# Norm sums and step gate sums in three bf16 parts, and the running maximum on every partition

### What does this kernel compute?

```python
def rmsnorm(x, g):
    xf = x.astype(jnp.float32)
    y = xf * lax.rsqrt(jnp.mean(xf * xf, axis=-1, keepdims=True) + EPS)
    return (y * g.astype(jnp.float32)).astype(x.dtype)
...
    b = jnp.cumsum(lf, axis=-1)
    dmat = jnp.where(causal, b[..., :, None] - b[..., None, :] + li[..., None, :], -jnp.inf)
    inter = b + m[..., None]
    m_t = jnp.maximum(inter, jnp.max(dmat, axis=-1))
...
    h = rmsnorm(x, g_norm1) * (1 + sc1) + sh1
    z = h @ w_in
    log_f = jax.nn.log_sigmoid(gates[..., M_HEADS:])
    h_m, attn, state = mixers(mq, mk, mv, log_i, log_f, aq, ak, av, sinks)
    x = x + ga1 * mix
    h2 = rmsnorm(x, g_norm2) * (1 + sc2) + sh2
    u = jnp.square(jax.nn.relu(h2 @ w_up))
    x = x + ga2 * (u @ w_down)
```

### What was edited?

The fp32 operand of each norm sum and of the blocks' gate sums is split on VectorE into three bf16 parts whose sum is the operand (round, subtract, round, subtract). The sums are then bf16 matmuls of the three parts: three accumulated passes for a norm, and one pass over 12 columns, added up after it by a reduction, for the gates. The running maximum is held on all 128 partitions; the block's maximum is spread by a transposition of a broadcast column. The prefix tiles' sums are as they were. Several small tiles now share storage: the parts of the norm sums lie in Pm[3] and mixB.

```diff
             def n1(i_, T):
                 e.wait_ge(S("d_r1"), i_ + 1)
                 pb = ring(("n1", i_), "a_rs1", 2 * i_ + 1)
-                e.matmul(pb[:, 0:T], lhsT=ones_f[:, :], rhs=rs1[:, 0:T], start=True, stop=True).then_inc(S("p_n1"), 1)
+                for s in range(3):
+                    i = e.matmul(pb[:, 0:T], lhsT=ones_b[:, :], rhs=rb1[:, s, 0:T], start=(s == 0), stop=(s == 2))
+                i.then_inc(S("p_n1"), 1)
...
             def gates_a(k):
                 T = Tk(k)
-                e.wait_ge(S("a_g"), 2 * k + 2)
-                pb = ring(("gt", k), "d_gt", 10 * k + 10)
-                e.matmul(pb[0:T, 0:4], lhsT=maskT[0:T, 0:T], rhs=lf[0:T, 0, :], start=True, stop=True)
-                e.matmul(pb[0:4, 4:5], lhsT=lf[0:T, 0, :], rhs=ones_f[0:T, 0:1], start=True, stop=True).then_inc(S("p_nf"), 1)
+                e.wait_ge(S("d_gt"), 12 * k + 5)
+                pb = ring(("gt", k), "d_gt", 12 * k + 10)
+                e.matmul(pb[0:T, 0:12], lhsT=maskb[0:T, 0:T], rhs=L3[0:T, :, :], start=True, stop=True)
+                e.matmul(pb[:, 12:24], lhsT=ones_b[0:T, :], rhs=L3[0:T, :, :], start=True, stop=True).then_inc(S("p_nf"), 1)
 
             def gates_b(k):
                 T = Tk(k)
-                e.wait_ge(S("d_gt"), 10 * k + 3)
-                e.transpose(out=bank(place[("gt", k)])[0:4, 128:128 + T], in_=A12[0:T, 0:4], identity=ident_f[0:T, 0:T]).then_inc(S("p_at"), 1)
+                e.wait_ge(S("d_gt"), 12 * k + 8)
+                e.transpose(out=bank(place[("gt", k)])[:, 128:128 + T], in_=GA[0:T, :], identity=ident_f[0:T, 0:T]).then_inc(S("p_at"), 1)
 
             def gates_c(k):
-                e.wait_ge(S("d_gt"), 10 * k + 8)
-                e.matmul(bank(place[("gt", k)])[:, 256:264], lhsT=ones_f[0:4, :], rhs=RH[:, :], start=True, stop=True).then_inc(S("p_mb"), 1)
+                e.wait_ge(S("d_gt"), 12 * k + 9)
+                e.transpose(out=bank(place[("gt", k)])[:, 256:384], in_=BM[:, 0:1].to_broadcast([128, 128]), identity=ident_f[:, :]).then_inc(S("p_mb"), 1)
...
+            def split(dst, src, sem, done):
+                n = nsp[sem]
+                nsp[sem] = n + 3
+                cp(dst[0], src, sem)
+                e.wait_ge(S(sem), n + 1)
+                tt(src, src, dst[0], ALU.subtract, sem)
+                e.wait_ge(S(sem), n + 2)
+                cp(dst[1], src, sem)
+                e.wait_ge(S(sem), n + 3)
+                tt(dst[2], src, dst[1], ALU.subtract, done)
...
+            def gates_s(k):
+                T = Tk(k)
+                e.wait_ge(S("a_g"), 2 * k + 2)
+                cp(L3[0:T, 0, :], lf[0:T, 0, :], "d_gt")
+                e.wait_ge(S("d_gt"), 12 * k + 2)
+                tt(lr[0:T, :], lf[0:T, 0, :], L3[0:T, 0, :], ALU.subtract, "d_gt")
+                e.wait_ge(S("d_gt"), 12 * k + 3)
+                cp(L3[0:T, 1, :], lr[0:T, :], "d_gt")
+                e.wait_ge(S("d_gt"), 12 * k + 4)
+                tt(L3[0:T, 2, :], lr[0:T, :], L3[0:T, 1, :], ALU.subtract, "d_gt")
...
             def gates_m(k):
...
-                red(bm[:, :], g[0:4, 128:128 + T], ALU.max, "d_gt")
-                e.wait_ge(S("d_gt"), 10 * k + 4)
-                tt(M4[:, :], bm[:, :], m[:, :], ALU.max, "d_gt")
-                e.wait_ge(S("d_gt"), 10 * k + 5)
-                ts(RH[:, 0:4], ident_f[0:4, 0:4], M4[:, 0:1], ALU.mult, "d_gt")
-                ts(RH[:, 4:8], ident_f[0:4, 0:4], m[:, 0:1], ALU.mult, "d_gt")
-                e.wait_ge(S("d_gt"), 10 * k + 7)
-                tt(m[:, :], M4[:, :], g[0:4, 4:5], ALU.subtract, "d_gt")
+                red(BM[0:4, :], bank(place[("gt", k)])[0:4, 128:128 + T], ALU.max, "d_gt")
...
...
                     h2(k - 1)
                 ffn(k, 12)
                 if k < NBLK:
+                    gates_s(k + 1)
                     gates_nf(k + 1)
```

More of the change, by code:

```diff
@@ L24 @@
 CST = (("cT", 16), ("ident", 128), ("maskT", 128), ("flag", 1), ("b_adaT", 48), ("gn1T", 8), ("gn2T", 8), ("bg", 8), ("gq", 1), ("gk", 1),
-       ("gkt", 128), ("sinks", 8), ("gmo", 4), ("stm", 1), ("stnT", 4), ("w_g", 64))
+       ("gkt", 128), ("sinks", 8), ("gmo", 4), ("stm", 4), ("stnT", 4), ("w_g", 64))
 NCST = sum(n for _, n in CST)
@@ L54, in build_program @@
     okp_d = dout("okp", [128, 128]); ovp_d = dout("ovp", [128, 128]); oCp_d = dout("oCp", [4, 128, 128])
-    onp_d = dout("onp", [128, 4]); omp_d = dout("omp", [4, 1])
+    onp_d = dout("onp", [128, 4]); omp_d = dout("omp", [1, 4])
     oks_d = dout("oks", [128, 128]); ovs_d = dout("ovs", [128, 128]); oCs_d = dout("oCs", [4, 128, 128])
-    ons_d = dout("ons", [128, 4]); oms_d = dout("oms", [4, 1])
+    ons_d = dout("ons", [128, 4]); oms_d = dout("oms", [1, 4])
     wup_s = nc.dram_tensor("wup_s", [8, 128, KC, 512], BF16, kind="Internal").ap()
@@ L80, in build_program @@
         cT = C["cT"].rearrange("p (k r) -> p k r", r=2)
-        muS = C["stm"][0:4, :]
         wg = sb("wg", [128, KC, 8], BF16)
@@ L84, in build_program @@
         ones_f = sb("ones_f", [128, 128], F32)
+        ones_b = sb("ones_b", [128, 128], BF16); maskb = sb("maskb", [128, 128], BF16)
         tblA = sb("tblA", [128, 2, 512], BF16); tblB = sb("tblB", [128, 2, 512], BF16)
@@ L101, in build_program @@
         ChatS = uT[:, 28:31, :].rearrange("p a b -> p (a b)").bitcast(F32)[:, 0:516].rearrange("p (h v) -> p h v", v=129)
+        vf0 = uT[:, 28:31, :].rearrange("p a b -> p (a b)").bitcast(F32)[:, 520:648]
         knS = uT[0:TS, 31, 0:256].bitcast(F32)
@@ L107, in build_program @@
         rs1 = sb("rs1", [128, 128], F32); rs2 = sb("rs2", [128, 128], F32)
+        wr_ = C["w_g"]
+        sta, st2, st3 = wr_[:, 0:8], wr_[:, 8:24], wr_[:, 24:32]
+        lr, MR, TOT = wr_[:, 32:36], wr_[:, 36:40], wr_[:, 40:44]
+        L3 = wr_[:, 44:50].bitcast(BF16).rearrange("p (s h) -> p s h", h=4)
+        GA = sb("GA", [128, 128], F32)
+        A12, MB, RH = GA[:, 96:128], GA[:, 80:88], GA[0:4, 88:96]
+        mu, M4, bm = GA[0:4, 77:78], GA[0:4, 78:79], GA[0:4, 79:80]
+        BM = sb("BM", [128, 1], F32)
         qT = sb("qT", [128, 4, 128], BF16); kT = sb("kT", [128, 4, 128], BF16)
@@ L112, in build_program @@
         knb = sb("knb", [128, 2, 2, 64], BF16)
-        knf = sb("knf", [128, 128], F32); vf = sb("vf", [128, 128], F32)
+        knf = sb("knf", [128, 128], F32)
         vsw = [sb("vsw%d" % i, [128, 2, 65], BF16) for i in range(5)]
@@ L121, in build_program @@
         Pm = [PmA[:, i, :] for i in range(4)]
+        rb1 = Pm[3][:, 0:384].rearrange("p (s t) -> p s t", t=128)
+        rb2 = mixB[:, 0:384].rearrange("p (s t) -> p s t", t=128)
+        vf = xb[1][:, 0, :]
         mixT = PmA[:, 0:2, :].rearrange("p a b -> p (a b)").rearrange("p (c t) -> p c t", t=128)
         gz = sb("gz", [128, 4, 8], F32); lf = sb("lf", [128, 4, 4], F32)
-        A12 = sb("A12", [128, 32], F32); G = sb("G", [128, 20], F32)
+        G = sb("G", [128, 20], F32)
         E = [sb("E%d" % i, [128, 20], F32) for i in range(2)]
-        MB = sb("MB", [128, 8], F32)
-        bm = sb("bm", [4, 1], F32); M4 = sb("M4", [4, 1], F32); RH = sb("RH", [4, 8], F32)
-        mu = sb("mu", [4, 1], F32)
         sqp = [sqf[:, :], wout[:, 0:2, :].rearrange("p a b -> p (a b)").bitcast(F32)]
         rsp = [PmA[:, 2 * i:2 * i + 2, :].rearrange("p a b -> p (a b)").bitcast(F32) for i in range(2)]
-        sta = sb("sta", [128, 8], F32); st2 = sb("st2", [128, 16], F32); st3 = sb("st3", [128, 8], F32)
         NCONST = 1
@@ L159, in chat_of, with mu_to @@
             return ChatS if k == 0 else Chat[:, :, :]
-        def mu_of(k):
-            return muS if k == 0 else mu
+        def mu_to(k):
+            return C["stm"] if k == 0 else GA[:, 8:12]
         def ffn_list():
@@ L254, in n2 @@
                 pb = ring(("n2", k), "a_rs2", 2 * k + 1)
-                e.matmul(pb[:, 0:T], lhsT=ones_f[:, :], rhs=rs2[:, 0:T], start=True, stop=True).then_inc(S("p_n2"), 1)
+                for s in range(3):
+                    i = e.matmul(pb[:, 0:T], lhsT=ones_b[:, :], rhs=rb2[:, s, 0:T], start=(s == 0), stop=(s == 2))
+                i.then_inc(S("p_n2"), 1)
             def n1p(t):
@@ L342, in gates_a, with mu_rep @@
                 T = Tk(k)
-                e.wait_ge(S("a_g"), 2 * k + 2)
-                pb = ring(("gt", k), "d_gt", 10 * k + 10)
-                e.matmul(pb[0:T, 0:4], lhsT=maskT[0:T, 0:T], rhs=lf[0:T, 0, :], start=True, stop=True)
-                e.matmul(pb[0:4, 4:5], lhsT=lf[0:T, 0, :], rhs=ones_f[0:T, 0:1], start=True, stop=True).then_inc(S("p_nf"), 1)
+                e.wait_ge(S("d_gt"), 12 * k + 5)
+                pb = ring(("gt", k), "d_gt", 12 * k + 10)
+                e.matmul(pb[0:T, 0:12], lhsT=maskb[0:T, 0:T], rhs=L3[0:T, :, :], start=True, stop=True)
+                e.matmul(pb[:, 12:24], lhsT=ones_b[0:T, :], rhs=L3[0:T, :, :], start=True, stop=True).then_inc(S("p_nf"), 1)
             def gates_b(k):
                 T = Tk(k)
-                e.wait_ge(S("d_gt"), 10 * k + 3)
```

(84 more changed lines are left out.)

### What did one profiled run look like?

How to read it: one execution, slowest core, us unless ns; L and a number is a source line. 1 busy time by engine, 2 the same in 40 slices (tenths; PEclk the granted TensorE clock), 3 DMA queues, 4 the chain that set the end, 5 groups by cost and what they waited for, 6 DMA issues and landing times.

```text
span 1847.6 us, 38417 instructions; the slowest of 8 cores (1839.0 to 1847.6 us)
## 1 busy us (share of the span) xinstructions
PE 1692.1 (92%) x13446; PEld 981.6 (53%) x13649; DVE 971.5 (53%) x2637; ACT 817.6 (44%) x1532; POOL 96.5 (5%) x180
## 2 busy tenths in 40 slices
PE   1689968787999999999999999999999999999997
PEld 0345535665555555555555555555555555555443
DVE  4267565765555565555555555555555555543210
ACT  4568534544543354345434543454345433442210
POOL 2110011100000000000000000000000000000000
PEclk9999987788999999999999999999999999999998
DMA  9899685896223422342234223422342234224543
GB/s 193 187 204 219 152 140 178 156 223 194 104 107 128 169 103 103 127 165 103 102 128 164 101 106 127 165 103 103 127 170 104 104 126 160 92 92 143 183 154 122
DMA packets 49545, 260.09 MB, mean 141 GB/s; under 512 B 5712, under 2 KB 9712, under 8 KB 25680
## 3 DMA queue, kind: packets, MB, share of 16 engines
q1 hardware_dynamic: 25872, 172.79, 26.9%
q0 software_dynamic: 23488, 84.84, 20.4%
HBM read 260.99 MB, written 34.48 MB: 160 GB/s over the span
## 4 chain that ended last, share of the span: by engine, by line
PE 78%; DMA 7%; DVE 5%; issue 4%; ACT 4%; POOL 1%; DVEq 0%; ACTq 0%; POOLq 0%; SPq 0%
PE psp L461 22%; PE psp L483 22%; PE psp L235 13%; PE psp L317 6%; PE psp L445 6%; DMA sb_h2T<-w_ada 2%; DMA wdn_s<-sb_fs 2%; DMA wdn_s<-sb_uT 2%; ACT sb_uT L615 1%; PE psp L413 1%; PE psp L435 1%; PE psp L425 1%; DVE sb_hT L948 1%; ACT sb_PmA L615 1%; ACT sb_Eo L615 1%
## 5 line engine op out<-in xcount | busy, mean ns | idle before, releaser
L461 PE MATMUL psp<-sb_h2T,sb_fs 128*128 128x512 bf16 x1972 | 463.7, 380 | 7.3 <-DMA sb_fs<-wup_s 3.0
L483 PE MATMUL psp<-sb_uT,sb_fs 128*128 128x512 bf16 x1975 | 461.0, 379 | 4.0 <-issue 0.2
L461 PEld LDWEIGHTS psp<-sb_h2T,sb_fs 128*128 128x128 bf16 x2048 | 193.2, 98 | 204.0 <-issue 5.4
L483 PEld LDWEIGHTS psp<-sb_uT,sb_fs 128*128 128x128 bf16 x2048 | 193.4, 98 | 201.2
L615 ACT ACTIVATE sb_uT<-psp 128x512 bf16<-128x512 f32 x288 | 172.1, 597 | 248.8 <-PE psp L461 235.6
L953 DVE SCALAR_TENSOR_TENSOR sb_xr<-psp,sb_modT,sb_xr 128x128 f32<-128x128 f32 (+1 forms) x320 | 119.9, 425 | 276.5 <-PE psp L445 148.7
L235 PE MATMUL psp<-sb_win,sb_hT 128*128 128x512 bf16 (+3 forms) x1018 | 230.6, 367 | 3.7 <-issue 1.4
L943 DVE TENSOR_TENSOR sb_uT<-sb_uT 128x512 bf16<-128x512 bf16 x256 | 108.2, 423 | 212.8 <-ACT sb_uT L615 212.5
L235 PEld LDWEIGHTS psp<-sb_win,sb_hT 128*128 128x128 bf16 (+1 forms) x1056 | 105.3, 101 | 107.3 <-issue 11.3
L615 ACT ACTIVATE sb_sq<-sb_xr 128x1024 f32<-128x1024 f32 x48 | 99.0, 2062 | 117.1 <-DVE sb_rs L963 90.1
L317 PE MATMUL psp<-sb_hT,sb_win 128*128 128x128 bf16 (+1 forms) x2112 | 128.1, 219 | 0.7 <-DVE sb_G L943 0.5
(11 more groups left out here) (214 smaller groups left out, 1765.3 us busy)
## 6 DMA issues: line engine op xcount, KB each, us to landing
sb_fs<-wup_s SPq DMA_DIRECT2D x64, 1024.0 KB, 4.8
sb_fs<-wdn_s SPq DMA_DIRECT2D x64, 1024.0 KB, 5.1
sb_xr<-xp SPq DMA_DIRECT2D x8, 2048.0 KB, 13.9
sb_xb<-xmb SPq DMA_DIRECT2D x32, 512.0 KB, 6.5
ym<-sb_xr POOLq DMA_DIRECT2D x64, 256.0 KB, 4.4
sb_xr<-xm POOLq DMA_DIRECT2D x12, 1024.0 KB, 7.4
sb_fs<-w_ada POOLq DMA_DIRECT2D x24, 256.0 KB, 21.6
sb_h2T<-w_ada POOLq DMA_DIRECT2D x24, 256.0 KB, 27.1
```

Of the source, the lines that this page charges most:

```text
L461: i = e.matmul(pb, lhsT=fs[q % 2][:, kc, (s % 4) * 128:(s % 4 + 1) * 128], rhs=h2T[u % 2][:, kc, :], start=(kc == 0), stop=(kc == KC - 1))
L483: i = e.matmul(pb, lhsT=w[:, j, :], rhs=uT[:, j, :], start=(j == 0), stop=(j == 31))
```

### What were the times without the change?

| | before |
|---|---|
| median of 3 runs | 1851.38 us (1847.43 to 2135.89) |
| span of the profiled execution, slowest core | 1847.6 us |
| its cores | 1839.0 to 1847.6 us, granted clock 0.968 to 0.971 |
| TensorE busy | 1692.1 us (92%) |
| VectorE (DVE) busy | 971.5 us (53%) |
| ScalarE (ACT) busy | 817.6 us (44%) |
| chain that ended last | TensorE 78%, DMA 7%, DVE 5%, issue 4%, ACT 4% |
| TensorE idle before L351 (`gates_b`), for DVE | 14.0 us in 12 waits |
| TensorE idle before L345 (`gates_a`), for ACT | 13.1 us in 7 waits |

### Faster or slower?

Run time went up by 8.4%.

The changed kernel takes 2004.91 us against 1850.78 us before (medians of 6 runs each): 1.0839 times the time before, 95% interval 1.0823 to 1.0855, about 154 us slower. Disturbed executions on either side are left out of this ratio. I had predicted 1932 us.

The account below looks back on a forecast made before the run. It took TensorE as the limit (busy 551.23 of 560 us), VectorE work being free unless TensorE waits for it. Its terms, 104 - 8 + 8 - 23 = +81 us, gave 1932 us, range 1895 to 1965.

Parts of the forecast that it names:

- The wait behind VectorE's queue: At the blocks' gate sum: TensorE waits for the split behind other VectorE work, 45, 21 and 38 us, together 104 us.
- the old wait at the next gate step: At the transposition of A12, the gate step after the gate sum: TensorE's wait there shrinks by 8 us.
- The step that failed: Matmuls behind each gate-sum wait: the prediction gave no term for their speed or for TensorE's clock.
- The saving from bf16 sums: Two norm sums and gate sum per block: 0.2 to 0.3 us saved on each, 0.7 us per block, 23 us.
- The blocks before the sixth: The first six blocks, with little FFN work: they lose some 8 us.
- The other side that the prediction named: At the gate sum: stalls of only 1 us per block, 26 us, nearly paid by 23 us saved: 1855 us; within 2%: 0.12.

### Why was the prediction right in its direction and wrong in its size?

The main cause of the measured slowdown is that TensorE, the limiting engine, waits for VectorE at the blocks' gate sum. In the 26 block steps that are interleaved with the FFN these waits are 103.8 us, where there were 6.4 us of waiting at the next gate step before, and the idle time lowers TensorE's clock, from 1.00 to 0.96 on average there. Adding only that wait to the kernel before made it 2010.89 us, as slow as the changed one (2004.91 us); moving only the four split operations ahead of VectorE's other work brought the changed kernel to 1880.88 us.

- **The wait behind VectorE's queue: right.** The prediction worked out 104 us for 26 steps from where VectorE stood in the old trace: 3.5 us in a step with up-projections, 3 us in one with down-projections, 6.4 us in a tile's last step, where VectorE has more to do ahead of the split. The trace after shows 103.8 us, with 3.3 us in the up step shown and 6.1 us at the tile end shown. It took off 8 us for the old wait at the next gate step, the transposition of what VectorE works out from the sum; 6.4 us in this stretch did vanish.
- **The step that failed: TensorE's clock after the waits, which the prediction left out.** It took the matmuls behind each wait to be as fast as before. Behind a wait of 6.12 us the granted clock was 0.50, and eight matmuls of 512 columns took 3.60 instead of 1.89 us. With the wait alone added to the kernel before, the 26 steps took 145.6 us more, and the waits were 95.6 us more; the other 50.0 us are the size of the missing term. That it is the clock, and not the waiting, was shown by keeping TensorE busy with useless matmuls during the waits of the changed kernel: it was held up nearly as long (100.7 against 103.8 us), and the kernel became 41.6 us faster. The Trainium skill (TensorE: Matmul & The Clock Gate, "HAM oscillation — how this bites in real kernels") says of a loop in which TensorE waits for a DMA in every turn that the clock's fall is paid in every turn. The trace agrees for waits on VectorE: half clock after 23 of these 26 waits, none between block 6 and the last block in the kernel before.
- **The saving from bf16 sums was oversized.** The prediction put 0.7 us per block, 23 us in all, on it, and read 0.5 us of TensorE off each fp32 sum. Two overlapping records of 0.32 us are not 0.5 us of the engine: the next weights were loaded 0.22 us later, against 0.13 us (first norm) or 0.23 us (second norm) with three bf16 passes. Changing the norm sums alone gave 1850.46 against 1851.49 us, no measurable gain; the 26 steps became 4.8 us shorter, and block 6 was reached 4.5 us later. Against the kernel before with the wait alone, the changed kernel's 26 steps are 9.8 us shorter (1342.3 against 1352.1 us), and it reaches block 6 7.6 us later. Over the whole run it is 6 us faster by the medians, and the 95% intervals of the two ratios overlap. So the new arithmetic as a whole gives back some 6 us, if anything, 17 us less than predicted. The Trainium skill (Perfetto Trace Analysis, "Tensor Engine Instruction (MATMUL, LD_WEIGHTS)") says that the end of such a record is estimated by the profiler and not observed; the pair of 0.49 and 0.22 us here agrees.
- **The blocks before the sixth: right in kind, low in size.** The prediction put 8 us there without working it out; block 6 is reached 17.5 us later. The wait alone, in the kernel before, accounts for 9.9 us, near the predicted figure. The other 7.6 us came with the new arithmetic. Why it costs there was not tested; these steps have little FFN work to cover anything, and already before the change the clock was below full there (0.90 from 330 to 560 us).

The terms together, in the 26 steps: 103.8 - 6.4 = 97.4 us for the waits, about 50 us for the clock and about 10 us given back by the new arithmetic make some 138 us, where 135.8 us were measured. The last two are taken over from the kernel with the wait alone, so this is an estimate. With 17.5 us before block 6 and 2.4 us behind block 32 the measured parts are the difference of the two spans (2003.3 - 1847.6 = 155.7 us). Of the 73 us by which 1932 us fell short, some 50 us are the clock; the smaller saving and the blocks before the sixth are most of the rest.

The other side that the prediction named, VectorE arriving with a lag of only 1 us a step, for which it gave 1855 us, is what moving the split ahead makes of the kernel: 0.5 us a step at the gate sum, and 1880.88 us. Even then the change doesn't pay.

### What carries over to other kernels?

When work moves from an engine that is idle on average to one that is "only 53% busy", look at what stands ahead of it in that engine's list at the moment when the limiting engine needs it: four operations of 0.16 us cost 3 to 6 us a step here, because of where they stood. Price a new wait of TensorE twice, once for itself and once for the matmuls behind it; here that second price was about half of the first (50.0 us beside 95.6 us, with the wait alone). And don't read what a small matmul costs from its busy time: the distance to the next group's weight load is nearer, and the length of a whole step with and without it decides (0.18 us here). Count the records (x7 beside x8) before trusting a gap.

### What did the runs show of the hardware that I had not expected?

- The clock's fall is not the same after every wait. Behind the wait of 3.26 us in the up step at 915 us it stayed at 1.00 in all windows that followed; behind one of 3.34 us in a down step at 809 us it was 0.50. Nor is it the length of the wait alone: of two waits of 3.19 us in the same trace, the one at 550 us was followed by half the clock and the one at 1171 us was not. What tells them apart was not tested.

```profile
912.00:916.00 4.00, 0.60 (x11) 0.39 (x10) 3.09 (x12) 0.96 (x3) 0.00 (x0) 1.00 0.64 223
916.00:928.00 12.00, 12.00 (x84) 6.38 (x81) 5.22 (x17) 5.05 (x11) 0.00 (x0) 1.00 0.29 109
```

```profile
808.00:812.00 4.00, 2.65 (x22) 1.59 (x23) 2.39 (x14) 0.00 (x0) 0.54 (x1) 0.50 0.68 270
```

```profile
550.27 0.17 PE L357 MATMUL psp<-sb_cst,sb_maskb 128*128 128x12 bf16 x1 [3.19 <-DVE sb_cst L961]
...
1171.15 0.17 PE L357 MATMUL psp<-sb_cst,sb_maskb 128*128 128x12 bf16 x1 [3.19 <-DVE sb_cst L961]
```

```profile
552.00:555.00 3.00, 3.00 (x11) 1.19 (x9) 0.90 (x5) 0.74 (x3) 0.00 (x0) 0.51 0.15 57
...
1172.00:1176.00 4.00, 4.00 (x26) 2.00 (x23) 1.86 (x7) 1.45 (x5) 0.00 (x0) 1.00 0.05 18
```

- Useless work can be faster than none: with 384 matmuls more the changed kernel was 41.6 us faster, and its mean clock in the 26 steps 0.99 instead of 0.96. In these steps 34.7 of the 37.8 us gained are not explained by a shorter hold-up.
- An fp32 sum of 128 columns held TensorE for 0.22 us by the distance of weight loads, three bf16 passes for 0.13 us at the first norm and 0.23 us at the second. Measured over whole steps, both norm sums together gave back 0.18 us, and a split keeps VectorE for 1.35 us (894.53 to 895.88 us in the trace after).
